# A hybrid decoder layer: conditioning scale applied ahead of the shift, and conditioning calls spread over other slots

## What was changed

The rows are scaled as soon as the scale is known, and the shift goes through the projections as two more columns (one for the prompt, one for the sample), whose products are added when a tile is read out of PSUM. So the scale groups of the conditioning product come first and the shift groups in slots 0 to 11. The first four tiles are K heads 4 to 7; for them the shift's product is made as a 25th group (`KB`), with four calls against the K weights, and added by `k_shift`. Eight calls stand ahead of slot 0, 28 in slots 0 to 11, 48 in slots 12 to 32 (where there were 56 in 3 to 32) and 16 in the V slots (there were 8), two at one place. The 32 state-space pairs lie in slots 12 to 33. Work of VectorE, ScalarE and of buffers moves with it.

```diff
-KINDS = "uuukkufukukukukkk"
+KINDS = "kkkkuuufuukuukukk"
+KHEAD = [4, 5, 6, 7, 0, 1, 2, 3]
 UT, FT_, KT_ = ([c for c, x in enumerate(KINDS) if x == y] for y in "ufk")
 VT_ = range(17, 25)
 EARLY = 3
-TILES = [(c, s) for s in range(2) for c in range(EARLY)] + [(c, s) for c in range(EARLY, 17) for s in range(2)]
+FIRST_U = 4
+TILES = [(c, s) for s in range(2) for c in range(EARLY)] + [(3, 0), (3, 1), (4, 0), (5, 0), (4, 1), (5, 1)]
+TILES += [(c, s) for c in range(6, 17) for s in range(2)]
...
-ADA_ORDER = [0, 4, 1, 5, 2, 6, 3, 7] + list(range(8, 24))
+ADA_ORDER = [4, 5, 6, 7, 0, 1, 2, 3, 24] + list(range(8, 24))
 NADA = 8 * len(ADA_ORDER)
-ADA1 = 8
+ADA1 = 9
+KB = 8
 ADA2 = len(ADA_ORDER) - ADA1
 CPAD = 2 * ADA2 - 2
-EARLY_AT = [40, 46, 52]
+BEFORE = 8
+ADA_EARLY = [(0, 2), (0, 5), (0, 7), (1, 2), (1, 5), (1, 7), (2, 2), (2, 5)]
+ADA_EARLY += [(g, k8) for g in range(3, 8) for k8 in (3, 7)] + [(8, 1), (8, 3), (8, 6), (9, 0), (9, 2), (9, 4)]
+ADA_EARLY += [(10, 1), (10, 4), (10, 7), (11, 2)]
+SUM_AT = {(1, 5): 2, (2, 7): 3, (5, 3): 4, (7, 3): 5, (8, 6): 6, (9, 7): 7, (11, 6): 8}
+assert BEFORE + len(ADA_EARLY) == 4 * ADA1
+OFFS_AT, GAIN_AT = (2, 0), (7, 5)
...
-    for slots, n, per in ((range(EARLY, Q0 - 1), 56, 2), (range(Q1 + 1, Q1 + 9), 8, 1)):
+    for slots, n, per in ((range(12, Q0 - 1), 48, 2), (range(Q1 + 1, Q1 + 9), 16, 2)):
...
-NADR, NADR1 = 3, 8
+NADR, NADR1 = 3, 7
+ADA_RING1 = [0, 1, 2, 3, 4, 5, 6, 7, 8, NADR + NADR1]
 NADAQ = 8 * ADA1 + 2 * sum(g < Q0 for g, _ in ADA_AT)
-ADA_SLOT = [a % (NADR + NADR1) if a < 8 * ADA1 else
+ADA_SLOT = [ADA_RING1[a % len(ADA_RING1)] if a < 8 * ADA1 else
...
-for _g in list(range(2 * EARLY, Q0)) + [9, 17, 22, 28]:
+PAIR0 = 12
+for _n in range(GP):
+    _g = PAIR0 + _n * (Q0 - PAIR0) // GP
...
+            if q == 0 and m == KB:
+                e.wait_ge(S("ada_m"), KB)
...
+                if m == KB:
+                    mm = nc.tensor.matmul(ps[4][32 * j:32 * j + 2, :], modT[:, k, :],
+                                          adr[ADA_SLOT[n + j // 2]][:, j % 2, :], start=k < 4, stop=k >= KC - 4)
+                    continue
...
-        def modulate(e, j):
+        def modulate_high(e, j):
 
             e.wait_ge(S("x_val"), 17)
-            e.wait_ge(S("ada_m"), 2 * j + 2)
+            e.wait_ge(S("ada_m"), j + 1)
             for k in range(4 * j, 4 * j + 4):
-                for i, cs in enumerate((slice(0, SEQ), slice(SEQ, NR_))):
-                    ins = nc.vector.tensor_scalar(xv[:, k, cs], xv[:, k, cs], modT[:, KC + k, i:i + 1],
-                                                  modT[:, k, i:i + 1], ALU.mult, ALU.add)
-                ins.then_inc(S("m_val"), 1)
+                nc.scalar.activation(xhi[:, k, 0:SEQ], xv[:, k, 0:SEQ], ACT.Copy,
+                                     scale=modT[:, KC + k, 0:1]).then_inc(S("m_hi"), 1)
+
+        def modulate(e, own, j):
+
+            e.wait_ge(S("x_val"), 17)
+            e.wait_ge(S("ada_m"), j + 1)
+            ks = slice(4 * j, 4 * j + 4)
+            sv, sh, sl = xv[:, ks, SEQ:NR_], xhi[:, ks, SEQ:NR_], xlo[:, ks, SEQ:NR_]
+            own(V.tensor_tensor(sv, sv, modT[:, KC + 4 * j:KC + 4 * j + 4, 1:2].to_broadcast([P, 4, NQ]), ALU.mult))
+            own(V.tensor_copy(sh, sv))
+            V.tensor_tensor(sl, sv, sh.bitcast(F32), ALU.subtract)
             for k in range(4 * j, 4 * j + 4):
                 e.wait_ge(S("m_hi"), k + 1)
-                nc.vector.tensor_tensor(xlo[:, k, :], xv[:, k, :], xhi[:, k, :].bitcast(F32),
-                                        ALU.subtract).then_inc(S("m_lo"), 1)
-
-        def modulate_high(e, j):
-            for k in range(4 * j, 4 * j + 4):
-                e.wait_ge(S("m_val"), k + 1)
-                nc.scalar.activation(xhi[:, k, :], xv[:, k, :], ACT.Copy).then_inc(S("m_hi"), 1)
+                V.scalar_tensor_tensor(xlo[:, k, 0:SEQ], xv[:, k, 0:SEQ], modT[:, KC + k, 0:1],
+                                       xhi[:, k, 0:SEQ].bitcast(F32), ALU.mult, ALU.subtract).then_inc(S("m_lo"), 1)
+
+        def shift_high(e, i):
+
+            e.wait_ge(S("ada_m"), 6 + 2 * i)
+            ks = slice(8 * i, 8 * i + 8)
+            nc.scalar.activation(xhi[:, ks, NR_:], modT[:, ks, :], ACT.Copy).then_inc(S("sh_hi"), 1)
+
+        def shift_low(e, i):
+
+            e.wait_ge(S("sh_hi"), i + 1)
+            ks = slice(8 * i, 8 * i + 8)
+            V.tensor_tensor(xlo[:, ks, NR_:], modT[:, ks, :], xhi[:, ks, NR_:].bitcast(F32),
+                            ALU.subtract).then_inc(S("sh_lo"), 1)
...
-            if s == 0 and c == 2:
-                e.wait_ge(S("Bb"), 2)
+            if c == FIRST_U:
+                e.wait_ge(S("sh_lo"), s + 1)
+            width = HALF[1] + 2 if c >= FIRST_U else HALF[1]
...
+                    mm = nc.tensor.matmul(ps[b + 1][:, 0:width], w, x[:, k, HALF[0]:HALF[0] + width], start=st,
+                                          stop=en)
...
+        def bias_keep(e, c):
+
+            n = sum(x >= FIRST_U and x != FT_[0] for x in range(c + 1))
+            nc.scalar.activation(bcol[:, :], proj_bias(c), ACT.Copy).then_inc(S("b_col"), 1)
+            e.wait_ge(S("b_col"), n)
...
+        def u_high(e, k):
+
+            c = UT[k]
             proj_done(e, c)
-            s0, s1 = proj_src(c)
-            if UT.index(c) >= 2:
-                e.wait_ge(S("u_sp"), UT.index(c) - 1)
-            for i, s in enumerate((s0, s1[:, 0:256])):
-                V.tensor_tensor(uT[:, UT.index(c) % 2, 256 * i:256 * i + 256].rearrange("p (b t) -> p b t", t=NO),
-                                s.rearrange("p (b t) -> p b t", t=NO),
-                                vm8[:, 4 * i:4 * i + 4].unsqueeze(2).to_broadcast([P, 4, NO]), ALU.mult)
-            V.tensor_copy(uT[:, UT.index(c) % 2, SEQ:], s1[:, 256:]).then_inc(S("uf_ev"), 1)
+            if k == 0:
+                e.wait_ge(S("ada_used"), 8 * KB + 4)
+            elif k == 1:
+                e.wait_ge(S("ada_t"), ADA1)
+            else:
+                e.wait_ge(S("u_row"), 4 * k - 4)
+            bias_keep(e, c)
+            for i, s in enumerate(proj_src(c)):
+                ins = nc.scalar.activation(uhi[k % 2][:, 256 * i:min(256 * i + 256, NR_)], s, ACT.Identity,
+                                           bias=bcol[:, i // 2:i // 2 + 1])
+            ins.then_inc(S("u_hi"), 1)
...
+        def k_shift(e, i):
+
+            e.wait_ge(S("ada_m"), ADA1)
+            h = KHEAD[i]
+            nc.scalar.activation(kT[:, h, 0:SEQ], kT[:, h, 0:SEQ], ACT.Identity, bias=bK[:, i, 0:1])
+            nc.scalar.activation(kT[:, h, SEQ:], kT[:, h, SEQ:], ACT.Identity, bias=bK[:, i, 1:2])
...
+                if (g, k8) in ADA_EARLY:
+                    ada_mm(e, 2 * (BEFORE + ADA_EARLY.index((g, k8))))
+                if (g, k8) in SUM_AT:
+                    ada_sum(e, SUM_AT[g, k8])
+                if (g, k8) == OFFS_AT:
+                    page_offs(e)
+                if (g, k8) == GAIN_AT:
+                    gain_spread(e)
...
-            turned = 0
-            for n in range(0, 8 * ADA1, 2):
-                ada_mm(e, n)
-                if n % 8 == 4 and n >= 8:
-                    ada_sum(e, n // 8 - 1)
-                if n in (10, 12, 16, 18, 20):
-                    turn_rows(e, turned)
-                    turned += 1
-                if n == 28:
-                    e.wait_ge(S("totl"), 1)
-                    nc.tensor.matmul(ps[7][0:PAGES, 0:H], later, totl[:, :], start=True, stop=True).then_inc(
-                        S("offs"), 1)
-                if n == 36:
-                    gain_spread(e)
-                if n in EARLY_AT:
-                    proj_mm(e, EARLY_AT.index(n), 0, between)
-            ada_sum(e, ADA1 - 1)
-            for c, half in TILES[EARLY:]:
+            for x in range(4):
+                ada_mm(e, 2 * x)
+                if x >= 1:
+                    turn_rows(e, x - 1)
+            turn_rows(e, 3)
+            ada_mm(e, 8)
+            ada_sum(e, 0)
+            turn_rows(e, 4)
+            for x in range(5, 8):
+                ada_mm(e, 2 * x)
+            ada_sum(e, 1)
+            for c, half in TILES:
...
             own(V.memset(scT[:, :, :], 0.0))
             e.wait_ge(S("cons_in"), 16)
             ssm_lambda(e, own)
-            norm_rows(e, own, 0)
-            norm_rows(e, own, 1)
-            norm_rows(e, own, 2)
+            for t in range(4):
+                norm_rows(e, own, t)
             own(V.tensor_scalar(badaT[:, KC:], badaT[:, KC:], 1.0, None, ALU.add))
+            norm_rows(e, own, 4)
             ada_bias(e, 0)
-            norm_rows(e, own, 3)
-            norm_rows(e, own, 4)
+            w_low(e, 0)
+            modulate(e, own, 0)
+            ada_bias(e, 1)
+            w_low(e, 1)
+            modulate(e, own, 1)
             page_sums(e, own)
-            ssm_gain(e, own)
-            ada_bias(e, 1)
-            modulate(e, 0)
-            ada_bias(e, 2)
-            page_decay(e, own)
-            ada_bias(e, 3)
```

(186 more changed lines are left out.)

86 lines of the change are left out of this document (48 added, 38 removed).

## The computation

```python
def _trunk_layer(x, c, attend, h0, w_ada, b_ada, w_in, b_f, w_o, ...):
    mod = (jax.nn.silu(c) @ w_ada + b_ada).reshape(bsz, N_MOD, 1, D_MODEL)      # D_MODEL = 2048, N_MOD = 6
    shift1, scale1, gate1, shift2, scale2, gate2 = (mod[:, i] for i in range(N_MOD))
    h = _layer_norm(x) * (1 + scale1) + shift1
    q, k, v, f_logit, u = jnp.split(h @ w_in, cuts, axis=-1)
    logf = jax.nn.log_sigmoid(f_logit + b_f)
    att = attend(q, k, v, logf)                       # prompt, or new rows against paged cache
    ssm, h_re, h_im = _s5(u, h0, ...)                 # linear recurrence over the rows, 64 groups
    mix = jnp.concatenate([att, ssm], axis=-1) @ w_o
    x = _layer_norm(ALPHA * x + (1 + gate1) * mix, ln1_g, ln1_b)
    h2 = _layer_norm(x) * (1 + scale2) + shift2
    m = jnp.square(jax.nn.relu(h2 @ w_up)) @ w_down
    x = _layer_norm(ALPHA * x + (1 + gate2) * m, ln2_g, ln2_b)
    return x, k, v, logf, h_re, h_im
```

## Baseline

| | us |
|---|---|
| median of 3 runs | 1076.28 (1075.78 to 1078.35) |
| span of the profiled execution, slowest core | 1071.0 |
| spans of the 8 cores | 1062.6 to 1071.0 |
| TensorE busy | 991.4 (93%) |
| VectorE busy | 816.3 (76%) |
| ScalarE busy | 589.8 (55%) |
| GpSimd busy | 150.2 (14%) |
| DMA, mean over the span | 293 GB/s, 314.17 MB |

### Profiler output for the unedited kernel

How to read it: one execution, slowest core, us unless ns; L and a number is a source line. 1 busy time by engine, 2 the same in 40 slices (tenths; PEclk the granted TensorE clock), 3 DMA queues, 4 the chain that set the end, 5 groups by cost and what they waited for, 6 DMA issues and landing times.

```text
span 1071.0 us, 16359 instructions; the slowest of 8 cores (1062.6 to 1071.0 us)
## 1 busy us (share of the span) xinstructions
PE 991.4 (93%) x6333; PEld 668.4 (62%) x6333; DVE 816.3 (76%) x1383; ACT 589.8 (55%) x843; POOL 150.2 (14%) x254
## 2 busy tenths in 40 slices
PE   0578989999999999999997999999999999999988
PEld 0235668888888885867885654455555555555543
DVE  7284486779998787787652578798888888888877
ACT  1141247777786756222223554477777777777762
POOL 3242322122222200012324200000000000000000
PEclk9985999999999999999997898799999999999998
DMA  8999999897898876855758999999999999999991
GB/s 270 333 331 325 297 340 300 273 326 272 290 297 304 274 278 224 248 190 159 231 206 264 307 336 329 343 314 339 331 331 339 323 342 329 329 340 325 341 332 72
DMA packets 88076, 314.17 MB, mean 293 GB/s; under 512 B 12008, under 2 KB 12472, under 8 KB 87152
## 3 DMA queue, kind: packets, MB, share of 16 engines
q1 hardware_dynamic: 54112, 191.61, 53.9%
q0 software_dynamic: 33568, 121.27, 34.4%
q10 hardware_dynamic: 320, 0.26, 0.1%
HBM read 311.72 MB, written 1.38 MB: 292 GB/s over the span
## 4 chain that ended last, share of the span: by engine, by line
PE 69%; DMA 15%; DVE 10%; ACT 3%; issue 2%; POOL 0%; ACTq 0%; DVEq 0%; POOLq 0%
PE psb L724 12%; PE psb L725 11%; PE psb L1369 9%; PE psb L1371 9%; PE psb L1370 9%; DMA adr<-ada 7%; PE psb L439 7%; DVE wlo L411 5%; DMA rawr<-wst 4%; ACT whi L405 2%; DMA rawx<-wst 2%; PE psb L939 2%; PE psb L1435 1%; PE psb L1041 1%; PE psb L1342 1%
## 5 line engine op out<-in xcount | busy, mean ns | idle before, releaser
L411 DVE TENSOR_TENSOR wlo<-raw,whi 128x1024 fp32r<-128x1024 f32 x95 | 115.3, 1221 | 58.7 <-ACT whi L405 56.2
L439 PE MATMUL psb<-adr,scT 128*32 128x512 f32 x768 | 107.8, 664 | 52.3 <-DMA adr<-ada 47.1
L424 POOL DMA_DIRECT2D adr<-ada x192 | 102.1, 538 | 368.9 <-PE psb L439 332.1
L405 ACT ACTIVATE whi<-raw 128x1024 fp32r<-128x1024 f32 x95 | 100.1, 1058 | 63.5 <-DMA raw<-wst 31.0
L411 DVE TENSOR_TENSOR wlo<-rawx,whi 128x1024 fp32r<-128x1024 f32 x100 | 117.9, 1221 | 10.2 <-ACT whi L405 10.0
L724 PE MATMUL psb<-xhi,whi 128*128 128x256 f32 x400 | 122.1, 305 | 0.0
L725 PE MATMUL psb<-xlo,whi 128*128 128x264 f32 x400 | 114.2, 286 | 0.0
L725 PE MATMUL psb<-xhi,whi 128*128 128x264 f32 x400 | 113.8, 285 | 0.0
L725 PE MATMUL psb<-xhi,wlo 128*128 128x264 f32 x400 | 113.8, 284 | 0.0
L724 PE MATMUL psb<-xhi,wlo 128*128 128x256 f32 x400 | 112.8, 282 | 0.0
L724 PE MATMUL psb<-xlo,whi 128*128 128x256 f32 x400 | 112.6, 282 | 0.0
(11 more groups left out here) (322 smaller groups left out, 1953.8 us busy)
## 6 DMA issues: line engine op xcount, KB each, us to landing
adr<-ada POOLq DMA_DIRECT2D x192, 512.0 KB, 10.0
rawx<-wst SPq DMA_DIRECT2D x100, 512.0 KB, 18.7
raw<-wst SPq DMA_DIRECT2D x95, 512.0 KB, 8.4
rawr<-wst SPq DMA_DIRECT2D x68, 512.0 KB, 18.2
rawp<-wst SPq DMA_DIRECT2D x36, 512.0 KB, 18.4
rawn<-wst SPq DMA_DIRECT2D x24, 512.0 KB, 18.3
rawm<-wst SPq DMA_DIRECT2D x24, 512.0 KB, 18.3
xrow<-x SPq DMA_DIRECT2D x4, 1024.0 KB, 18.6
```

The lines of the kernel that those rows point to most:

```text
L405: nc.scalar.activation(whi[W_SLOT[g]][:, :], raw[RAW_SLOT[g]][:, :], ACT.Copy).then_inc(S("w_hi"), 1)
L411: nc.vector.tensor_tensor(wlo[W_SLOT[g]][:, :], raw[RAW_SLOT[g]][:, :], whi[W_SLOT[g]][:, :].bitcast(F32), ALU.subtract).then_inc(S("w_lo" ...
L424: e.dma_start(adr[ADA_SLOT[n]][:, :, :].rearrange("p k n -> p (k n)"), a["ada"][n]).then_inc(S(f"adr{ADA_SLOT[n]}"), 16)
L439: mm = nc.tensor.matmul(ps[4][32 * j:32 * j + 32, :], scT[:, k, c0:c0 + 32], adr[ADA_SLOT[n + j // 2]][:, j % 2, :], start=k < 4 and m <= ...
```

## Expected

Conditioning loads were taken to bound the front, then TensorE from about 205 us to the Q tiles, with VectorE close behind. Sum: 1076 - 15 (Q tiles) + 10 (V slots) - 4 (filled waits) = 1067 us, range 1050 to 1082.

## Timing with the edit

New time over old: 1.032, so slower.

The changed kernel takes 1111.14 us (median of 4 runs, 1107.28 to 1112.75), the kernel before 1076.05 us on the same chip. The ratio is 1.032, with a 95% interval of 1.0295 to 1.0346: slower by about 35 us. Some executions of every kernel run some per cent longer with the cores of a die at a lower clock; the medians and comparisons here leave them out.

A forecast was written before the change was run, and what follows sets the result against it.

The forecast's parts named there:

- The start: Front: first projection slot starts after eight conditioning calls instead of twenty-one, at about 67 us, 35 us earlier.
- Reaching slot 12: Front: 72 us of slots, 26 of calls, some 20 for sums, gain spread, slow clock and short waits; about 185 us.
- The gain of 15 us at the Q tiles: End of the front: Q tiles start near 385 us instead of about 400, a gain of 15.
- Slots 12 to 33: 22 slots, 48 calls, all 32 state-space pairs: 195 us for TensorE, some stalls as VectorE needs about the same time.
- The V slots: Eight more calls of 1.00 us on TensorE give back 8 us; 2 added for the ring.
- The ring: V slots: two calls at one place use all four buffers; load, issue and release about fill a slot; 2 us added.
- the 4 us taken off: V slots: 4 us subtracted for waits that the V calls fill where VectorE sets the pace.
- The clock: Before slot 12: the slow clock shares some 20 us with sums, the gain spread and short waits.
- The stages behind: Later stages, after the V slots: shift unchanged.
- The other side: Weight splits held 1 us a slot in 22 slots, ring stalls 1 to 2 a V slot: about 1085 us; slower 0.20.

## Review

### Why the prediction was wrong

The prediction was 1067 us and faster; the kernel takes 1111.14 us and is 3.2% slower. The main cause is that the time gained at the start was lost again in new waits in two places, and in work that the old wait at the start had covered. In slots 12 to 33, ScalarE's order and VectorE's backlog together hold TensorE up: with ScalarE's order changed and three of four levels of VectorE's trees left out the kernel took 1093.87 us, 17.3 less. In the V slots, sixteen conditioning calls go through four buffers: with the old share of eight the kernel took 1094.59 us, 16.6 less, and slots 50 to 60 fell from 114.2 to 96.0 us.

**The start.** It said that the first slot would start at 67 us, 35 us earlier. It starts at 55.6, 46.1 earlier. That the rows and not the loads would set the start was right; the term was too small, in favour of the change. It took the 66 us at which the last rows are turned in the kernel before for the rows' own time. But they were late there because VectorE's queue held the fourth group of rows behind a conditioning sum that waited for loads (19.2 us on core 0), and the change puts all five groups ahead of it: VectorE's last statistics of the rows end at 58.5 to 60.3 us before and at 41.0 to 41.6 us after.

**Reaching slot 12.** It said about 185 us, and 186.2 was measured, but out of two errors that cancel. The start was 11 us early, and the stretch took 130.6 us, not 118. Slot 1 takes 17.0 us: on core 6 a weight load takes 16.64 us from issue to landing, among conditioning loads and with the DMA engines busy 0.99 of that time, and ScalarE has a conditioning sum that TensorE needs in its queue behind the split of that weight. Slot 9 takes 17.1 us, since slot 10 waits 6.7 us for the last shift group. Copying the input matrix later on ScalarE gave back 1 us of that and nothing at the end (1111.47 us): VectorE's queue, with that matrix and the splits ahead of the shift's columns, held it. The gain of 15 us at the Q tiles was counted from about 400 us; they start at 397.6 in the kernel before, so that 385 would have been a gain of 12.6.

**Slots 12 to 33: the step that failed most.** It counted 195 us for TensorE and some stalls, and put the Q tiles at 385. The count of the work was right: 6.0 us a slot, 0.925 a call and 0.57 a pair give 194.6 us. The stretch took 220.0, so the stalls were 25 us and not about 5, and Q starts at 406.2. The prediction compared VectorE's total with TensorE's total and took near equality for little loss. What counts is the order in each queue. VectorE's busy time over 186 to 400 us hardly grew on core 2, from 185.6 to 188.4 us. In slots 23, 25 and 29 an input tile ends and two pairs stand, and ScalarE reads the tile, which it can do only at the end of the slot, ahead of the first pair, for which TensorE waits 2.4 us each time; with a wait of 1.9 us in slot 18 and one of 0.9 in slot 21 that makes 10.1 us. Slots 23, 25 and 29 take 12 us for 9 us of work. With that order alone changed they take 9.1 to 9.2 us, but the kernel still takes 1108.39 us: VectorE's backlog, with 32 trees in 22 slots instead of 25, then holds slots 20 and 21 and the first Q slots. With the trees cut to one level and the old order it took 1104.69 us. Each hides the other: 2.8 and 6.5 us alone, 17.3 together.

**The V slots.** It gave back 8 us for eight calls and 2 for the ring, and took 4 off again for waits that the calls would fill. Slots 50 to 60 took 20.0 us more. The eight calls' time was right. The ring was named and undersized: two calls at one place use all four buffers, so the next blocks are issued only when these are used, and TensorE waits until they land (10.78 us after the issue in one slot of core 6) although the DMA engines are idle a third of the time. On core 2 slots 50 to 60 took 22.6 us more: 8 for the calls, 8.3 of waits for conditioning blocks and decay rows, and, as an estimate from a granted clock of 0.94 over 124 us, some 7 for the clock. One call in each half slot cut the waits for the blocks on one core from 9.7 to 1.9 us, but moved the last call, and the page loads that follow it, half a slot back, and the kernel still took 1106.73 us. For the 4 us taken off no run shows anything: the V slots gave back nothing beyond their waits and calls.

The page "DMA: Bandwidth & Descriptors" of the Trainium skill advises, in its section "Rules for kernel authors", to issue a load early and to wait for its semaphore late. The trace agrees: with eight calls TensorE has no wait for a conditioning block in the V slots and a clock of 1.00, with sixteen through the same four buffers it waits 4.7 to 9.7 us on each core and the clock is 0.94 on core 2.

**The clock.** The prediction gave it a few microseconds at the start only. Matmuls follow one another every 0.12 us in the undisturbed stretch and every 0.22 us, at the lower of the clock's two levels (1.2 of 2.4 GHz), behind four of the five new waits on core 2 and behind three on core 0; over 186 to 400 us the granted clock is 0.96 on core 2, and 1.00 in the kernel before and with both holds taken away. So the waits cost more than themselves: five make 10.1 us, and slots after them run long too (10.5 us in slot 24 for 8.4 us of work, and 8.5 with ScalarE's new order). As an estimate, 0.96 over 214 us is some 17 us at the lower level, which loses 8 to 9 us; with the waits that is 19 of the 23 us that core 2 took above the count of its work. The page "TensorE: Matmul & The Clock Gate" of the Trainium skill says in "What's actually happening" that "the default state is throttled, and activity releases the throttle". The trace agrees: the lower level stands behind waits, and with TensorE at work again the matmuls return to 0.12 us.

**The stages behind.** It said that they shift unchanged, and that was right: +28.0 us at slot 61, +28.3 us at the end.

**The other side.** The sentence on a slower end named both causes, the dense pairs at 1 us a slot and the ring at 1 to 2 us a V slot, and put the time at 1085 us. The causes were right. By its own terms, 22 us and 8 to 16 us on top of 1067, it should have said 1097 to 1105. The sizes were 25 us in 22 slots and 12 us beyond the calls' own time in the V slots. What that sum lacked besides is that the slowest core counts: the medians of the cores are 28.3 us apart, the slowest cores 37.6, as the cores' spans spread over 21.4 us and not 8.4.

**What is not settled.** With the calls' share, ScalarE's order and the trees all relieved the kernel still took 1087.03 us, 11 above the kernel before. The loads are then busy 0.98 of the time in slots 12 to 33, and slots 7 to 11 lose 16 to 18 us in every run, about 8 of them for sums and a gain spread that the old front had covered and 6.7 for the wait for the last shift group in the changed kernel. Moving VectorE's work out of the way there was not tried. Why the cores drift apart is open too: with eight calls in the V slots these take the same time on every core, but the spans still lie 20.0 us apart.

### What to carry to other kernels

Starting a dense phase earlier gains only what the phase can then keep: count what the old wait covered, and look in each in-order queue at what stands ahead of the thing that the critical engine waits for, slot by slot, since totals below 100% say nothing about that. Two holds can hide each other, so undoing one and seeing little clears neither; take both away together. A load ring that one burst uses up completely has no prefetch, whatever the mean bandwidth leaves free.

### What was not expected of the hardware

Short waits can cost more than their length: behind four of five waits of TensorE of 0.9 to 2.4 us on core 2, matmuls came at 0.22 us instead of 0.12 for a few microseconds, as at half the clock (from 297.40 to 299.97 us in the chain). It is not so behind every wait: the one of 0.9 us has none of it, on core 0 a wait of 2.4 us has none, and with ScalarE's new order two waits of 2.5 and 2.6 us on core 2 have none. And eight cores that began in step (slot 0 between 54 and 56 us) drifted 21.4 us apart by the end, where in the kernel before they lay 8.4 apart.
